# A chunked RWKV-7 recurrence on one core: operands of one product kind moved to the other partition half, and the product kinds paired on PE's quarters

## The chip, the cores and the metric

One core of a Trainium2 chip runs the whole program. The time is the device time of one execution in microseconds (us); the median of the runs of a kernel is compared. The core has five engines that are named here as the profile names them: PE (TensorE, matrix products; PEld is its weight load), DVE (VectorE), ACT (ScalarE), POOL (GpSimd) and SP (SyncE, which here only issues transfers). PE's array has 128 rows (the partitions that an operand is read from) and 128 columns (the partitions of PSUM that a result is written to). A product of two 64 x 64 operands uses one quarter of it: the row half is the partition half of its operands, the column half is the partition half of its result.

## The reference

The input is 512 tokens of width 1024. One layer is computed: an RMS norm, a bidirectional RWKV-7 token mixer, a residual, an RMS norm, an expert-choice SwiGLU mixture of 16 experts, a residual, and a final norm. The mixer, per head of width 64 and in both directions, is the recurrence

```
def step(state, inp):
    r_t, w_t, k_t, v_t, kk_t, a_t = inp
    sa = einsum('bhvk,bhk->bhv', state, kk_t)
    state = (state * w_t - sa[..., None] * (kk_t * a_t) + v_t[..., None] * k_t)
    return state, einsum('bhvk,bhk->bhv', state, r_t)
```

(broadcast axes left out), run once forward and once reversed over the 512 tokens for 16 heads; the two outputs are added. All values are float32.

## The kernel before, in words

The program has four stages: `mix_inputs` (norm, projections, decays), `recurrence`, `mix_output` (head norm, output projection, router) and `experts`. The change is in `recurrence` alone.

The recurrence is done in chunks of 64 tokens. A unit n (0 to 7) is one 128-token tile in one direction: even units go forward, odd ones backward, and a unit holds 2 chunks (q = 0, 1) of 16 heads. Heads are stored in pairs: e = 0 or 1 says which partition half of a buffer holds the head (`rows(e)`), c = 0 to 7 counts the pairs, and "slot" is 2c + u with u the chunk.

Within a unit PE works in two halves. The first computes, for each of the 32 head-chunks, the inverse of a 64 x 64 triangular matrix, from inverses of its 16 x 16 diagonal blocks, in two levels. A level is: a cross product of the scores SC with X (into banks pI), masked by DVE into W (`cross`, L1043); then the updates of X and of its transpose XT by products of XT and W, added by DVE (`add_to`, L1049). At the second level only XT is updated. All of these go through `fill` (L864 to L868), 16 products a call, with operands and result on the same half: e = 0 uses the quarter (0, 0), e = 1 the quarter (1, 1). `fill_with_values` (L885) is one fill in whose loop the value part of the first R is put as well (SC with UV), whose operands lie on rows(1 - e) and whose result lies on rows(e). `turn_keys` (L841) transposes keys in between.

The second half solves: R gets a value part (`sum_r`) and a state part (`sum_r_state`), ACT writes its negative RN (`negated_r`, L784), `solve_u` (L917) multiplies XT by RN, ACT and DVE copy U (`removed`), `sum_state` and `add_state` step the state S, and then the same follows for the second chunk, whose R needs the new state. `sum_y_state` and `sum_y` form the output. In the gaps stand the scores of unit n + 2 (`scores`, L837): four groups, each of which fills both banks pS, which DVE masks into SC (`masked`, L1036) before the next group may write them.

The order on PE and DVE is written out by hand in the two `for n in range(UNITS)` loops (L970, L1082). Engines wait for each other by semaphores that count up (FILLS is 10 fills a unit).

The diagonal blocks are inverted by POOL. For that the scores make a round trip through DRAM, which SP issues in order (L718 to L726): after the last mask of unit n + 2, `blocks` spills SC (L680) and, when that has landed, reads the diagonal blocks with one partition a block into NB (L684). `base` on POOL (L742) sets XB to the unit matrix (L756), does 15 elimination steps of two operations each, and writes the transpose (L765). `inverses` writes both to DRAM (L692) and loads X (a = 1) and XT (a = 0) from there (L700). The off-diagonal parts of these squares in DRAM are zero. In one turn of the loop SP first waits for y of unit n - 1, then issues `load_v(n + 1)`, `load_pair(n + 2)` (queries and keys for the scores), `inverses(n + 1)` and `blocks(n + 2)`.

A unit begins on PE with waits for both X and XT of that unit (L974). Unit 7 has the output gates ahead of it (`output_gates`, L951), and units 6 and 7 have no scores, as there is no unit n + 2.

Of the kernel before, what the change touches and what calls it, by code (L numbers as in the profile page):

```python
# [564 lines left out]
def recurrence(nc, io, scr, keep):  # L565
# [8 lines left out]
    with ExitStack() as ctx:  # L574
# [82 lines left out]
        def _(sp):  # L657
# [28 lines left out]
            def inverses(n):  # L686
# [50 lines left out]
        def _(pool):  # L737
# [4 lines left out]
            def base(n):  # L742
# [9 lines left out]
                pool.wait_ge(blocks_in, 16 * (n + 1))  # L752
# [3 lines left out]
                link(pool.tensor_copy(XB[:, 0].rearrange("p s t -> p (s t)"), con[:, C_EYE:C_EYE + BASE * BASE]))  # L756
                for k in range(BASE - 1):
# [66 lines left out]
        def _(pe):  # L824
# [39 lines left out]
            def fill(n, bank, g, lhsT, rhs):  # L864
                for j in range(DC):
                    for e in range(2):
                        mm = pe.matmul(pI[bank][rows(e), HEAD * j:HEAD * j + HEAD], lhsT(e, DC * g + j), rhs(e, DC * g + j), start=True, stop=True)
                mm.then_inc(inv_mm, 1)  # L868

            def scored(n):  # L870
                return lambda e, slot: SC[n % 3][rows(e), e, slot // 2, slot % 2, 0:HEAD]

            def of(buffer):
                return lambda e, slot: buffer[rows(e), slot, :]

            def sum_r(n, q):

                u = half(n, q)
                for c in range(DC):
                    for e in range(2):  # L880
                        mm = pe.matmul((pT[0], pI[0])[q][rows(e), HEAD * c:HEAD * c + HEAD], SC[n % 3][rows(1 - e), e, c, u, 0:HEAD],
                                       UV[n % 2][rows(1 - e), e, c, u, :], start=c == 0, stop=False, skip_group_check=True)
                mm.then_inc(r_part, 1)

            def fill_with_values(n):  # L885

                u = half(n, 0)
                for j in range(DC):
                    for e in range(2):
                        mm = pe.matmul(pI[1][rows(e), HEAD * j:HEAD * j + HEAD], scored(n)(e, DC + j), of(X)(e, DC + j), start=True, stop=True)  # L890
                        if j == DC - 1 and e:
                            mm.then_inc(inv_mm, 1)
                    for e in range(2):
                        mm = pe.matmul(pT[0][rows(e), HEAD * j:HEAD * j + HEAD], SC[n % 3][rows(1 - e), e, j, u, 0:HEAD],
                                       UV[n % 2][rows(1 - e), e, j, u, :], start=j == 0, stop=False, skip_group_check=True)
                mm.then_inc(r_part, 1)

            def sum_r_state(n, q):

                u = half(n, q)  # L900
                pe.wait_ge(r_part, 2 * n + q + 1)
                if q == 0 and n >= 2:
                    pe.wait_ge(state_ready, n - 1)
                for c in range(DC):
                    for e in range(2):
                        mm = pe.matmul((pT[0], pI[0])[q][rows(e), HEAD * c:HEAD * c + HEAD], QR[n % 3][rows(e), c, u, 0:HEAD],
                                       S[n % 2][q][rows(e), c, :], start=False, stop=True, skip_group_check=True)
                mm.then_inc(r_mm, 1)

            def solve_u(n, q):  # L910
                u = half(n, q)
                pe.wait_ge(r_ev, 2 * n + q + 1)
                for c in range(DC):
                    for e in range(2):
                        if q == 0 and e == 0 and c % 4 == 0:
                            pe.wait_ge(inv_ev, FILLS * n + 9 + c // 4)
# [876 lines left out]
```

## Time and profile before

| | us |
|---|---|
| three runs | 1561.09, 1561.3, 1561.9 (median 1561.3) |
| the profiled execution | 1561.45, its span 1559.6 |
| PE busy | 1451.3 (93%) |
| DVE busy | 502.2 (32%) |
| ACT busy | 243.4 (16%) |
| POOL busy | 180.3 (12%) |
| DMA | 495.07 MB, mean 317 GB/s |

The span is the time from the first to the last instruction; what lies around it makes the time. Busy time is the union of an engine's instructions. The ends of matrix products are modelled, so starts are read rather than ends. A product of float32 operands leaves two records (a transpose one). PEclk in a row is the share of full clock that was granted. "[1.17 <-DMA XT<-scratch_inverses]" at the end of a row is the idle time ahead of it on its engine, and what ended it.

### The profile page before, as it was taken

The page shows a single profiled execution, that of the slowest core. Times are in us where ns is not written, and L with a number is a line of the kernel's source. Part 1 is how long each engine was busy: PE and PEld are TensorE (multiplying, and loading weights), DVE is VectorE, ACT ScalarE, POOL GpSimd, SP SyncE. Part 2 cuts the span into 40 slices and gives each one's busy share as a digit, 9 for nine tenths or more (in the row PEclk, how much of TensorE's full clock was granted, in tenths as well). Part 3 has the DMA queues.
Part 4 walks back from the last instruction along what each step waited for, and adds up shares of the span by engine and source line. Part 5 has one row for each costly group of instructions (what it writes and reads, how often), then busy time and mean ns, then how long its engine had stood idle before and what let it go on. Part 6 is the DMA issues. An engine that isn't in the chain of part 4 may idle for free.

```text
span 1559.6 us, 25585 instructions
## 1 busy us (share of the span) xinstructions
PE 1451.3 (93%) x11276; PEld 721.6 (46%) x11276; DVE 502.2 (32%) x717; ACT 243.4 (16%) x399; POOL 180.3 (12%) x341
## 2 busy tenths in 40 slices
PE   7999979999889998999989989989989989989996
PEld 6344434888887654434324324324324324324332
DVE  7888932554554575001201201201201201201113
ACT  3455500111113221100000000000000000000002
POOL 1434622243223210000000000000000000000000
PEclk9999989999999999999999999999999999999998
DMA  8066576575656635799999999999999999999995
GB/s 279 24 172 178 166 266 176 102 182 125 153 135 170 238 147 216 300 428 427 431 428 432 430 429 433 430 428 432 430 430 435 429 429 434 430 427 434 421 425 215
DMA packets 198068, 495.07 MB, mean 317 GB/s; under 512 B 141360, under 2 KB 166960, under 8 KB 177504
## 3 DMA queue, kind: packets, MB, share of 16 engines
q1 hardware_dynamic: 197472, 491.88, 81.3%
q0 software_dynamic: 512, 1.93, 0.4%
q8 instruction: 69, 1.13, 0.3%
q14 instruction: 15, 0.12, 0.0%
HBM read 465.47 MB, written 28.33 MB: 317 GB/s over the span
## 4 chain that ended last, share of the span: by engine, by line
PE 44%; DMA 12%; DVE 2%; issue 1%; ACT 1%; DVEq 0%; SPq 0%
PE pD L1595 14%; PE pU L1565 11%; DMA ring<-in_exp_w_up 11%; PE pG L1565 9%; PE pG L1538 5%; PE pX L1526 4%; DMA ring<-in_exp_w_down 2%; DVE res L1713 1%; DVE scores_or_gates L1733 1%; PE pX L1576 1%; PE pD L1538 0%; ACT xin L1654 0%; PE pX L1614 0%; DVE res L1751 0%; ACT hidT L1671 0%
## 5 line engine op out<-in xcount | busy, mean ns | idle before, releaser
L1733 DVE TENSOR_TENSOR scores_or_gates<-scores_or_gates,pU 128x512 f32<-128x512 f32 x32 | 20.6, 684 | 737.7 <-PE pU L1565 737.7
L1565 PE MATMUL pU<-ring,xin 128*64 128x512 f32 x768 | 176.9, 616 | 26.6 <-DMA ring<-in_exp_w_up 26.6
L1565 PE MATMUL pG<-ring,xin 128*64 128x512 f32 x768 | 169.7, 594 | 6.4 <-DMA ring<-in_exp_w_gate 5.5
L1595 PE MATMUL pD<-ring,hidT 128*64 128x512 f32 x768 | 168.1, 593 | 2.3 <-ACT hidT L1671 2.1
L1565 PEld LDWEIGHTS pU<-ring,xin 128*64 128x64 f32 x768 | 55.8, 142 | 146.0 <-issue 106.5
L1538 PE MATMUL pG<-scores_or_gates 128*128 128x512 f32 x232 | 112.8, 618 | 3.4 <-DVE res L1713 1.9
L1595 PEld LDWEIGHTS pD<-ring,hidT 128*64 128x64 f32 x768 | 55.3, 137 | 108.2 <-issue 106.4
L1565 PEld LDWEIGHTS pG<-ring,xin 128*64 128x64 f32 x768 | 53.6, 137 | 110.3 <-issue 102.0
L1713 DVE TENSOR_TENSOR res<-res,pG 128x512 f32<-128x512 f32 x116 | 78.8, 687 | 43.7 <-PE pG L1538 43.6
L1538 PEld LDWEIGHTS pG<-scores_or_gates 128*128 128x128 f32 x232 | 37.0, 188 | 78.9 <-DVE res L1713 55.1
L1526 PEld LDWEIGHTS pX<-pick,y 128*128 128x128 f32 x512 | 60.9, 199 | 6.6 <-issue 4.2
L1526 PE MATMUL pX<-pick,y 128*128 128x128 f32 x512 | 61.3, 282 | 2.4 <-DVE pick L1703 2.4
L1313 PE MATMUL mo_ps<-lent_slot,turned_in 128*128 128x512 f32 x128 | 57.2, 604 | 0.7 <-ACT turned_in L1251 0.7
L465 PE MATMUL mi_ps<-y,lent_slot 128*128 128x512 f32 x128 | 57.1, 599 | 0.0
L1595 PE MATMUL pD<-lent_slot,hidT 128*64 128x512 f32 x256 | 56.7, 595 | 0.1
L1565 PE MATMUL pG<-lent_slot,xin 128*64 128x512 f32 x256 | 56.3, 592 | 0.0
L1565 PE MATMUL pU<-lent_slot,xin 128*64 128x512 f32 x256 | 56.3, 592 | 0.0
L465 PE MATMUL mi_ps<-scores_or_gates,lent_slot 128*128 128x512 f32 x128 | 56.2, 592 | 0.0
L1674 ACT ACTIVATE scores_or_gates<-pD 128x512 f32<-128x512 f32 x32 | 17.4, 594 | 215.9 <-PE pD L1595 215.9
L1654 ACT ACTIVATE xin<-pX 128x512 f32<-128x512 f32 x16 | 9.6, 597 | 262.3 <-PE pX L1526 262.3
L1671 ACT ACTIVATE hidT<-pX 128x512 f32<-128x512 f32 x32 | 18.2, 595 | 177.4 <-PE pX L1576 177.4
L859 PE MATMUL pT<-rows_or_scores,y 128*128 128x512 f32 x64 | 31.6, 648 | 11.1 <-PEq L188 11.1
(263 smaller groups left out, 1730.1 us busy)
## 6 DMA issues: line engine op xcount, KB each, us to landing
ring<-in_exp_w_down SPq DMA_DIRECT2D x18, 4096.0 KB, 25.8
ring<-in_exp_w_gate SPq DMA_DIRECT2D x18, 4096.0 KB, 31.5
ring<-in_exp_w_up SPq DMA_DIRECT2D x18, 4096.0 KB, 25.1
ring<-in_exp_w_gate SPq DMA_DIRECT2D x12, 2048.0 KB, 24.1
ring<-in_exp_w_up SPq DMA_DIRECT2D x12, 2048.0 KB, 19.1
ring<-in_exp_w_down SPq DMA_DIRECT2D x12, 2048.0 KB, 23.1
lent_slot<-in_exp_w_gate SPq DMA_DIRECT2D x6, 4096.0 KB, 28.7
lent_slot<-in_exp_w_down SPq DMA_DIRECT2D x6, 4096.0 KB, 30.8
```

The lines of the kernel that those rows point to most:

```text
L465: last = pe.matmul(ps[2 + m][:, :], w_ring[:, q % 2, m, k, P * (c % 2):P * (c % 2) + P], xm[(3 + m) % 2][:, k, :], start=k == 0, stop=k == ...
L859: mm = pe.matmul(pT[i % 2][:, :], y[:, :, :].rearrange("p t d -> p (t d)")[:, SEQ * k + P * t:SEQ * k + P * t + P], w_v[h][:, k, :], start ...
L1313: mm = pe.matmul(ps[4 + h][:, :], turned_in[:, c, :], w_out[:, c, HALF * h:HALF * h + HALF], start=c == 0, stop=c == DC - 1)
L1526: mm = pe.matmul(pX[g][:, P * c:P * c + P], h2[:, t, P * k:P * k + P], pick[:, t].rearrange("p e s -> p (e s)"), start=t == 0, stop=t == T ...
L1538: pe.matmul(banks[u % len(banks)][:, :], scatter[:, e, P * t:P * t + P], yexp[:, HALF * h:HALF * h + HALF], start=True, stop=True).then_in ...
L1565: mm = pe.matmul(psum[f // 2][HEAD * s:HEAD * s + HEAD, :], xin[:, k, e, :], w[:, FF * r + HALF * f:FF * r + HALF * f + HALF], start=k == ...
L1576: mm = pe.transpose(pX[j][:, P * c:P * c + P], features, ident)
L1595: mm = pe.matmul(pD[h][HEAD * s:HEAD * s + HEAD, :], hidT[:, j, c, HEAD * s:HEAD * s + HEAD], w[:, k, HALF * h:HALF * h + HALF], start=j = ...
L1671: act.activation(hidT[:, j].rearrange("p c s -> p (c s)"), pX[j][:, :], ACT.Copy).then_inc(hid_ev, 1)
L1674: act.activation(yexp[:, HALF * h:HALF * h + HALF], pD[h][:, :], ACT.Copy).then_inc(down_ev, 1)
L1713: dve.tensor_tensor(cols, cols, banks[u % len(banks)][:, :], ALU.add).then_inc(scat_add, 1)
L1733: dve.tensor_tensor(hid[:, j, :], silu[:, j, :], pU[j][:, :], ALU.mult).then_inc(hid_done, 1)
```

## The change

X stays where it was, head e on rows(e); XT is loaded on rows(1 - e). Cross products (`crossed`) take their operands from rows(e) and write their result to rows(1 - e), so that W lies on rows(1 - e), like XT. R is summed on rows(1 - e), so that RN lies there too. The kinds of product then fall on two pairs of quarters: cross products, the update of X, the state part of R and the solve have operands and result on different halves; the update of XT and the value part of R have them on the same half. Loops now alternate a pair of one kind with a pair of the other where both are to be done: `cross_with_values`, `update_both` (X and XT at the first level), `update_with_state` (XT at the second level; the state part of the first R is in it), and `solve_with_values` (the first solve; the value part of the second R is in it). `sum_y_state(n, 0)` stands ahead of the solve, the score groups begin right behind it, and the waits for X and XT are apart. DVE's order follows. SP issues the pair ahead of V; POOL sets the unit matrix ahead of its wait for the blocks.

```diff
@@ SP
-                        sp.dma_start(dst[rows(e), :, :], square("inverses", a, e)).then_inc(base_in[a], 16)
+                        sp.dma_start(dst[rows(e if a else 1 - e), :, :], square("inverses", a, e)).then_inc(base_in[a], 16)
...
-                load_v(n + 1)
                 if n and n + 2 < UNITS:
                     load_pair(n + 2)
+                load_v(n + 1)
                 inverses(n + 1)
@@ POOL
-                pool.wait_ge(blocks_in, 16 * (n + 1))
                 if n:
                     for a in range(2):
                         pool.wait_ge(base_out[a], 16 * n)
                 link(pool.tensor_copy(XB[:, 0].rearrange("p s t -> p (s t)"), con[:, C_EYE:C_EYE + BASE * BASE]))
+                pool.wait_ge(blocks_in, 16 * (n + 1))
@@ PE, the new helpers
+            def crossed(n, bank, e, j, slot):
+                return pe.matmul(pI[bank][rows(1 - e), HEAD * j:HEAD * j + HEAD], scored(n, e, slot), X[rows(e), slot, :], start=True, stop=True)
+
+            def turned_update(n, bank, e, j, slot):
+                return pe.matmul(pI[bank][rows(1 - e), HEAD * j:HEAD * j + HEAD], W[rows(1 - e), slot, :], XT[n % 2][rows(1 - e), slot, :],
+                                 start=True, stop=True)
...
+            def values_of_r(n, q, c, e):
                 u = half(n, q)
+                return pe.matmul((pT[0], pI[0])[q][rows(1 - e), HEAD * c:HEAD * c + HEAD], SC[n % 3][rows(1 - e), e, c, u, 0:HEAD],
+                                 UV[n % 2][rows(1 - e), e, c, u, :], start=c == 0, stop=False, skip_group_check=True)
...
+            def update_both(n, g):
+
+                for j in range(DC):
+                    slot = DC * g + j
+                    for e in range(2):
+                        mm = pe.matmul(pI[2 + g][rows(e), HEAD * j:HEAD * j + HEAD], XT[n % 2][rows(1 - e), slot, :], W[rows(1 - e), slot, :],
+                                       start=True, stop=True)
+                        if j == DC - 1 and e:
+                            mm.then_inc(inv_mm, 1)
+                    for e in range(2):
+                        mm = turned_update(n, g, e, j, slot)
+                mm.then_inc(inv_mm, 1)
+
+            def state_of_r(n, q, c, e):
                 u = half(n, q)
+                return pe.matmul((pT[0], pI[0])[q][rows(1 - e), HEAD * c:HEAD * c + HEAD], QR[n % 3][rows(e), c, u, 0:HEAD],
+                                 S[n % 2][q][rows(e), c, :], start=False, stop=True, skip_group_check=True)
+
+            def update_with_state(n, g):
...
+                for j in range(DC):
+                    for e in range(2):
+                        mm = turned_update(n, g, e, j, DC * g + j)
+                        if j == DC - 1 and e:
+                            mm.then_inc(inv_mm, 1)
+                    if j % 2 == 0:
+                        for e in range(2):
+                            state = state_of_r(n, 0, 4 * g + j // 2, e)
...
+            def solved(n, q, c, e):
+                return pe.matmul(pT[1 - q][rows(e), HEAD * c:HEAD * c + HEAD], XT[n % 2][rows(1 - e), 2 * c + half(n, q), :], RN[rows(1 - e), c, :],
+                                 start=True, stop=True)
+
+            def solve_with_values(n):
+                pe.wait_ge(r_ev, 2 * n + 1)
+                for c in range(DC):
+                    if c % 4 == 0:
+                        pe.wait_ge(inv_ev, FILLS * n + 9 + c // 4)
+                    for e in range(2):
+                        mm = solved(n, 0, c, e)
...
+                    for e in range(2):
+                        mm = values_of_r(n, 1, c, e)
+                mm.then_inc(r_part, 1)
@@ PE, the order of a unit
-                for a in range(2):
-                    pe.wait_ge(base_in[a], 32 * (n + 1))
+                pe.wait_ge(base_in[1], 32 * (n + 1))
...
-                fill_with_values(n)
+                cross_with_values(n)
+                pe.wait_ge(base_in[0], 32 * (n + 1))
                 for g in range(2):
...
-                    fill(n, 2 + g, g, of(XT[n % 2]), of(W))
-                    fill(n, g, g, of(W), of(XT[n % 2]))
+                    update_both(n, g)
                     turn_keys(n, (2 * g, 2 * g + 1))
-                sum_r_state(n, 0)
                 for g in range(2):
                     pe.wait_ge(inv_ev, FILLS * n + 3 + 2 * g)
-                    fill(n, 2 + g, g, scored(n), of(X))
+                    cross_fill(n, 2 + g, g)
                 for g in range(2):
                     pe.wait_ge(inv_ev, FILLS * n + 7 + g)
-                    fill(n, g, g, of(W), of(XT[n % 2]))
+                    update_with_state(n, g)
+                sum_y_state(n, 0)
                 if n:
                     pe.wait_ge(s_ev, steps_summed(n - 1))
-                solve_u(n, 0)
-                sum_r(n, 1)
+                solve_with_values(n)
+                if ahead:
+                    scores(n + 2, 0)
                 for e in range(2):
                     pe.wait_ge(u_ev[e], 2 * n + 1)
                 pe.wait_ge(tk_ev, 4 * (n + 1))
                 sum_state(n, 0)
-                sum_y_state(n, 0)
-                pe.wait_ge(s_ev, steps_summed(n - 1) + 1 if n else 1)
-                sum_r_state(n, 1)
-                if ahead:
-                    scores(n + 2, 0)
-                sum_y_state(n, 1)
                 if ahead:
                     scores(n + 2, 1)
-                solve_u(n, 1)
+                pe.wait_ge(s_ev, steps_summed(n - 1) + 1 if n else 1)
+                sum_r_state(n)
                 if ahead:
                     scores(n + 2, 2)
+                solve_second(n)
+                if ahead:
+                    scores(n + 2, 3)
+                sum_y_state(n, 1)
                 for e in range(2):
                     pe.wait_ge(u_ev[e], 2 * n + 2)
                 if ahead:
                     sum_state(n, 1)
-                    scores(n + 2, 3)
                 sum_y(n, 0)
                 sum_y(n, 1)
@@ DVE
                 removed(n, 0)
+                if ahead:
+                    masked(n + 2, 0)
                 add_state(n, 0)
...
                 if ahead:
-                    masked(n + 2, 0)
                     masked(n + 2, 1)
+                    masked(n + 2, 2)
                 removed(n, 1)
                 if ahead:
-                    masked(n + 2, 2)
+                    masked(n + 2, 3)
                     add_state(n, 1)
-                    masked(n + 2, 3)
```

## Rows read from the trace of the kernel before

**Rows 1.** Busy time by stage: us; each engine's busy time (instructions); granted clock; DMA share; GB/s.

```profile
274.77:522.88 248.11, 226.50 (x6096) 206.53 (x6096) 127.81 (x194) 43.27 (x75) 69.43 (x226) 0.98 0.59 139
...
620.74:1559.60 938.86, 885.53 (x4032) 345.47 (x4032) 127.36 (x196) 78.83 (x142) 0.00 (x0) 0.98 0.97 414
```

**Rows 2.** PE in order of time, unit 1: start, us, line, tiles, records, [idle before].

```profile
304.63 1.09 PE L867 MATMUL pI<-X,rows_or_scores 64*64 64x64 f32 x30
...
305.61 0.22 PE L890 MATMUL pI<-X,rows_or_scores 64*64 64x64 f32 x1
...
306.49 0.22 PE L890 MATMUL pI<-X,rows_or_scores 64*64 64x64 f32 x2
...
306.89 1.15 PE L867 MATMUL pI<-W,XT 64*64 64x64 f32 x32 [0.18 <-DVE W L1043]
307.88 1.10 PE L867 MATMUL pI<-XT,W 64*64 64x64 f32 x32
...
326.57 1.16 PE L837 MATMUL pS<-lent_slot 64*128 64x128 f32 x16 [0.37 <-DVE SC L1036]
...
329.10 1.16 PE L837 MATMUL pS<-lent_slot 64*128 64x128 f32 x16 [0.30 <-DVE SC L1036]
...
332.73 2.09 PE L940 MATMUL pI<-UV,rows_or_scores 128*64 128x64 f32 x64
334.75 1.09 PE L867 MATMUL pI<-X,scores_or_gates 64*64 64x64 f32 x30
```

**Rows 3.** VectorE in order of time, a mask in unit 1.

```profile
327.76 1.29 DVE L1036 TENSOR_TENSOR SC<-pS,con 128x512 f32<-128x512 f32 x2 [1.25 <-PE pS L837]
```

**Rows 4.** Transfers in order of their issue on SP: start, us of issuing, line.

```profile
296.67 2.15 SPq L700 DMA_DIRECT2D XT<-scratch_inverses  x2
304.03 1.92 SPq L680 DMA_DIRECT2D scratch_blocks<-scores_or_gates  x2
308.51 0.37 SPq L684 DMA_DIRECT2D NB<-scratch_blocks  x1
...
327.86 2.42 SPq L700 DMA_DIRECT2D XT<-scratch_inverses  x2
...
367.07 1.31 SPq L680 DMA_DIRECT2D scratch_blocks<-rows_or_scores  x2
...
394.16 3.49 SPq L700 DMA_DIRECT2D XT<-scratch_inverses  x2
...
458.32 1.51 SPq L700 DMA_DIRECT2D XT<-scratch_inverses  x2
462.09 1.31 SPq L680 DMA_DIRECT2D scratch_blocks<-rows_or_scores  x2
...
487.45 2.04 SPq L700 DMA_DIRECT2D XT<-scratch_inverses  x2
```

**Rows 5.** PE in order of time, the first products of units 4 and 6.

```profile
401.00 1.54 PE L867 MATMUL pI<-X,rows_or_scores 64*64 64x64 f32 x30 [2.98 <-DMA XT<-scratch_inverses]
...
463.92 1.09 PE L867 MATMUL pI<-X,SC 64*64 64x64 f32 x30 [1.17 <-DMA XT<-scratch_inverses]
```

**Rows 6.** GpSimd in order of time, where one inversion begins.

```profile
311.57 0.40 POOL L756 COPY XB<-con 128x256 f32<-128x256 f32 x1 [21.05 <-DMA NB<-scratch_blocks]
312.05 0.22 POOL L761 TENSOR_TENSOR step_sum<-NB,XB 128x15 f32<-128x15 f32 x1
```

**Rows 7.** Transfers by line in the recurrence: count, KB each, us from issue to landing.

```profile
lent_slot<-scratch_keys SPq DMA_DIRECT2D x3, 1024.0 KB, 8.0
```

**Rows 8.** Busy time by stretch: a stall, what followed; output gates; unit 7.

```profile
350.27:352.27 2.00, 0.00 (x1) 0.13 (x1) 0.00 (x0) 0.00 (x0) 1.53 (x7) 1.00 0.27 104
352.27:357.00 4.73, 4.72 (x98) 4.54 (x99) 0.69 (x1) 0.12 (x1) 1.52 (x5) 0.64 0.36 39
...
487.12:495.82 8.70, 7.85 (x20) 2.61 (x17) 6.18 (x8) 6.21 (x10) 0.00 (x0) 1.00 0.89 156
495.82:522.88 27.06, 24.00 (x689) 22.66 (x688) 12.01 (x16) 5.25 (x9) 4.24 (x2) 0.94 0.53 205
```

More of the change, by code:

```diff
@@ L862, in project_v, with scored @@
                     mm.then_inc(v_mm, 1)
-            def fill(n, bank, g, lhsT, rhs):
+            def scored(n, e, slot):
+                return SC[n % 3][rows(e), e, slot // 2, slot % 2, 0:HEAD]
+            def crossed(n, bank, e, j, slot):
[3 more added lines that the diff above has]
+                                 start=True, stop=True)
@@ L865, in fill, with cross_fill @@
+            def cross_fill(n, bank, g):
                 for j in range(DC):
                     for e in range(2):
-                        mm = pe.matmul(pI[bank][rows(e), HEAD * j:HEAD * j + HEAD], lhsT(e, DC * g + j), rhs(e, DC * g + j), start=True, stop=True)
+                        mm = crossed(n, bank, e, j, DC * g + j)
                 mm.then_inc(inv_mm, 1)
[L870 to L874, printed above, removed]
@@ L888, in fill_with_values, with cross_with_values @@
+            def cross_with_values(n):
                 for j in range(DC):
                     for e in range(2):
-                        mm = pe.matmul(pI[1][rows(e), HEAD * j:HEAD * j + HEAD], scored(n)(e, DC + j), of(X)(e, DC + j), start=True, stop=True)
+                        mm = crossed(n, 1, e, j, DC + j)
                         if j == DC - 1 and e:
@@ L893, in fill_with_values @@
                     for e in range(2):
-                        mm = pe.matmul(pT[0][rows(e), HEAD * j:HEAD * j + HEAD], SC[n % 3][rows(1 - e), e, j, u, 0:HEAD],
-                                       UV[n % 2][rows(1 - e), e, j, u, :], start=j == 0, stop=False, skip_group_check=True)
+                        mm = values_of_r(n, 0, j, e)
                 mm.then_inc(r_part, 1)
-            def sum_r_state(n, q):
-                u = half(n, q)
-                pe.wait_ge(r_part, 2 * n + q + 1)
-                if q == 0 and n >= 2:
-                    pe.wait_ge(state_ready, n - 1)
+            def update_both(n, g):
[9 more added lines that the diff above has]
+                mm.then_inc(inv_mm, 1)
@@ L904, in sum_r_state @@
+            def sum_r_state(n):
+                pe.wait_ge(r_part, 2 * n + 2)
                 for c in range(DC):
                     for e in range(2):
-                        mm = pe.matmul((pT[0], pI[0])[q][rows(e), HEAD * c:HEAD * c + HEAD], QR[n % 3][rows(e), c, u, 0:HEAD],
-                                       S[n % 2][q][rows(e), c, :], start=False, stop=True, skip_group_check=True)
+                        mm = state_of_r(n, 1, c, e)
                 mm.then_inc(r_mm, 1)
-            def solve_u(n, q):
-                u = half(n, q)
-                pe.wait_ge(r_ev, 2 * n + q + 1)
+            def solved(n, q, c, e):
+                return pe.matmul(pT[1 - q][rows(e), HEAD * c:HEAD * c + HEAD], XT[n % 2][rows(1 - e), 2 * c + half(n, q), :], RN[rows(1 - e), c, :],
+                                 start=True, stop=True)
@@ L913, in solve_u, with solve_second @@
+            def solve_second(n):
+                pe.wait_ge(r_ev, 2 * n + 2)
                 for c in range(DC):
                     for e in range(2):
-                        if q == 0 and e == 0 and c % 4 == 0:
-                            pe.wait_ge(inv_ev, FILLS * n + 9 + c // 4)
-                        mm = pe.matmul(pT[1 - q][rows(e), HEAD * c:HEAD * c + HEAD], XT[n % 2][rows(e), 2 * c + u, :], RN[rows(e), c, :],
-                                       start=True, stop=True)
+                        mm = solved(n, 1, c, e)
```

18 lines of the change are left out of this document (9 added, 9 removed).

## The prediction

> **What bounds the kernel now.** I read the profile from the outside in: time by stage, PE's order of time in one undisturbed unit, then the transfer queue, and only then PE's waits.
>
> By stage, the recurrence takes 248.11 us of the span, and after it the expert stage keeps the DMA engines 0.97 busy for 938.86 us [rows 1]. The loads of both later stages are issued as those stages begin or as their own buffers come free, so an earlier end of the recurrence should move everything behind it by the same amount. The gain is therefore read in the recurrence alone.
>
> Inside it, unit 1 runs from 304.63 to 334.75, 30.12 us, and PE is hardly ever idle [rows 2]. But PE is busy on half of its array. A row "x32" is 16 products (each leaves two records) and takes 0.99 us to the next start (306.89 to 307.88): both products of a pair sit on one diagonal of PE's quarters, and the next pair needs the same two quarters. Where two kinds share a loop (L890 with L894, 32 products, 64 records) the stretch from 305.61 to 306.49 holds nearly all of them: four quarters at work, twice the rate. The second half of a unit goes by another rhythm: four score groups start 2.53 us apart (326.57, 329.10), since VectorE masks each in 1.29 us before PE may overwrite the banks [rows 2, 3].
>
> Beside PE runs a serial loop on SP, GpSimd and the DMA engines: spill the masked scores of unit n+2 (L680), read the diagonal blocks back (L684), invert them on GpSimd, write the inverses (L692), load X and XT (L700), then the next unit's spill, because SP issues in order. From a spill's issue to the end of the last XT issue it takes 26.25 us (304.03 to 330.28), 30.58 (367.07 to 397.65) and 27.40 (462.09 to 489.49); the six of them average 28.0 [rows 4]. The unit's 30 to 33 us hide this loop nearly, not wholly: units 4 and 6 begin with waits of 2.98 and 1.17 us for XT [rows 5].
>
> **The change part by part.**
>
> *Four quarters instead of two.* Per unit three places change. The two updates of X and XT at the first level (four fills, 4 x 0.99 us) become two mixed loops, 2 x 0.99: minus 2.0. The state part of R, 0.99 us by itself today, goes into the second level's update: minus 1.0. The first solve and the value part of the second R, 2 x 0.99, become one mixed loop: minus 1.0. Together 4.0 us of PE in each of 8 units. The two plain cross fills of the second level and the first one stay unmixed.
>
> *Order in the unit.* From the same rows I walk a unit: cross fills 2.0; wait for W about 0.2 as today; two mixed updates and two key transposes 4.0; two cross fills 2.0; two updates with state 2.0; y's state part 1.0, moved here so that ScalarE's negated R and VectorE's last two additions (0.69 each) finish under it; mixed solve 1.0. That is 12.1. Then four score groups at about 2.6, with state sum, R, second solve each in a masking gap: the fourth ends at 12.1 + 3 x 2.6 + 1.1 = 21.0; y's state part 1.0, state sum 1.1, y 2.0: about 25.2 in place of 30.1. The moved waits have something behind them: sum_state now waits for U with the first score group ahead of it instead of the value part; the second solve's R is hidden by score group 2. In units 6 and 7, without scores, these covers are absent, so only 2.2 of the 4.0 us remains there (removed, add_state and negated R, about 0.95 each with their hand-overs, stand on the path).
>
> *Scores earlier.* The last mask of unit n+2 now ends near 22.6 of 25.2 us, 2.6 before the unit's end; today it ends at about the end. So the spill no longer waits for the scores; it waits for SP to finish the preceding X and XT.
>
> *GpSimd.* The copy of the unit matrix, 0.40 us (311.57) and 0.48 to the next start (312.05), moves ahead of the wait for the blocks: 0.5 us out of every turn of the loop [rows 6].
>
> *SP's order.* The pair load (two transfers of 1 MB; the later one lands 8.0 us after its issue [rows 7]) is issued ahead of the four V loads, so the next scores get their operands some 3 us earlier; they need this, as they start 12 us into a unit. The V loads land later, but are read only in the next unit. What is behind the diagonal read now is the pair, not V; I take no cost. *XT on the other half, waited for separately*: the same bytes in as many transfers; X alone starts a unit, XT is needed 2.0 us later.
>
> **The sum.** PE's unit of 25.2 is shorter than the loop, 28.0 - 0.5 = 27.5, so the loop sets the pace. Spill 2 can go when SP has issued XT of unit 1: 298.82 - 0.5, say 298.4 (the masks would allow 297.8) instead of 304.03. Five turns more: spill 7 at 298.4 + 5 x 27.5 = 435.9 instead of 462.09 [rows 4]. XT was in use 3.35 and 4.09 us after its last issue ended (397.65 to 401.00, 459.83 to 463.92) [rows 4, 5], so unit 6 can begin near 435.9 + 3.7 - 2.0 = 437.6, where it began at 463.92. It takes 23.20 - 2.2 = 21.0, to 458.6; the output gates 8.70 as now, to 467.3; unit 7 takes 27.06 - 2.2 = 24.9, to 492.2, against 522.88 [rows 8]. That is 30.7 us earlier. I take off 2 us: PE's own stalls with no releaser, and the low clock behind them (0.64 of full, that is mostly at 1.2 GHz, from 352.27 to 357.00 after PE had done nothing from 350.27 to 352.27 [rows 8]), are partly hidden in the 2.3 us that PE has over per unit, partly not. So 28.7: the profiled execution's 1561.45 (span 1559.6) becomes 1532.8; the runs' median lies 0.15 below that execution: 1533.
>
> **The rivals.**
>
> *A. Two at a time stays.* If the new mixtures did not share the array, the 4.0 us stay, the unit is about 29.2, and PE, not the loop, sets the pace. Six units took 463.92 - 274.8 = 189.1, which is 8.4 more than 6 x 30.12; without the two XT waits (4.15) 4.3 of stalls and low clock are left. So unit 6 would begin at 274.8 + 6 x 29.2 + 4.3 = 454.3, 9.6 earlier; units 6 and 7 gain nothing: 1552. For it: the orders of quarters are new. Against it: today's mixed loop runs at double rate with each of its two banks written from both row halves.
> The Trainium skill, "TensorEngine Tiling (Array Packing)", section "Restrictions and Gotchas", says that different row tiles cannot access one PSUM bank at the same time; by that rule the pairs of the mixed loops, whose two products write one bank from different row tiles, would go one after another, and the time would be this rival's. Rows 2 speak against it: 64 records in 0.9 us with exactly such pairs.
>
> *B. The loop runs at its best.* Were each turn like the fastest, 26.25 - 0.5 = 25.75, PE would set the pace: spill 7 at 298.4 + 5 x 25.75 = 427.2, 8.7 us earlier than in my sum: 1524.
>
> *C. The transfers collide: slower.* The diagonal read is 2048 pieces of 64 bytes by the code, and 2 MB are now issued right behind it. It takes some 3.1 us today (308.51 to GpSimd's copy at 311.57) [rows 4, 6]; if it had to share the engines with the pair, it would land with it, 8.0 and the 1 us between the issues, some 9 us after its own issue: 6 us on each turn, 33.5, and the spill right behind XT costs another 0.5 to 1. Five turns at 34.5 put spill 7 at 470.9; behind its own diagonal read there is no pair, so XT comes 28.0 + 3.7 later, unit 7 begins at 500.6 and ends, after 24.9, at 525.5, 2.6 later than today, and with the 2 us of stalls 4.6: 1566. It decides from a turn of about 34 on. Against it: today the four V transfers are issued right behind the same read, and it lands in 3.1 us all the same.
>
> **How the numbers follow.** The forecast 0.75, A 0.07, B 0.08, C 0.05, something between A and the forecast (the loop a microsecond or more longer, by contention from spills right behind XT) 0.05. The likeliest one's own range is 1526 to 1541: turns a microsecond either way over five to six turns, and 0 to 4 us of stalls. The range over the cases, 1522 to 1549, takes in B and the middle case. About 0.2%, 3 us, is what tells from no change: A, B and the forecast are faster; C is slower; of A I count 0.03 as the same, since the lost covers may eat its 9 us. Faster 0.92, same 0.03, slower 0.05.
>
> **What would show it.** Right: mixed update loops of 32 products in about 1.0 us (at lines of the update and the solve); spills 27 to 28 us apart, each within 0.2 us after the last XT issue instead of after a mask; units starting with a wait for X or XT of 1 to 2 us and 27.5 us apart; unit 7's gates near 458.6. Wrong: update loops of 2 us (A); spills waiting on masks or units without a wait at their start (B); the read of the diagonal blocks taking over 6 us (C). The forecast fails if the loop's transfers change their length, since six turns of it carry the whole sum.

## The result, and the profile of the changed kernel

The changed kernel takes 1551.74 us (median of 5 runs, 1550.53 to 1552.64) against 1561.09 us (1557.63 to 1561.9): a ratio of 0.9952, 95% interval 0.9937 to 0.9966. Its profiled span is 1549.8 us. The sign of the prediction came true, its size did not: 9 us were gained where 28 were forecast, and 1551.7 lies above the range of 1522 to 1549.

Busy time by stretch in the changed kernel, with the columns of [rows 1]: the recurrence, then units 1 to 6, the output gates and unit 7.

```profile
272.90:512.97 240.07, 200.17 (x6096) 179.85 (x6096) 126.74 (x194) 43.28 (x75) 68.98 (x225) 0.96 0.64 144
...
300.47:330.85 30.38, 25.04 (x790) 22.78 (x784) 16.61 (x26) 4.55 (x8) 9.25 (x32) 1.00 0.70 158
330.85:361.63 30.78, 25.91 (x788) 23.98 (x784) 16.59 (x26) 4.54 (x8) 9.35 (x32) 0.94 0.70 152
361.63:391.40 29.77, 25.63 (x788) 23.90 (x784) 16.51 (x26) 4.54 (x8) 9.25 (x32) 0.94 0.71 158
391.40:421.40 30.00, 24.62 (x790) 22.46 (x786) 16.51 (x26) 4.55 (x8) 9.36 (x32) 1.00 0.72 157
421.40:453.30 31.90, 26.93 (x788) 25.01 (x786) 16.51 (x26) 4.54 (x8) 9.25 (x32) 0.89 0.71 147
453.30:475.91 22.61, 19.02 (x691) 17.65 (x689) 10.76 (x17) 4.54 (x8) 8.95 (x31) 1.00 0.32 55
475.91:484.60 8.69, 7.84 (x19) 2.60 (x16) 6.17 (x8) 6.21 (x10) 0.00 (x0) 1.00 0.79 132
484.60:512.97 28.37, 20.77 (x689) 19.00 (x688) 11.84 (x16) 5.25 (x9) 4.24 (x2) 0.94 0.53 205
```

PE's busy time in the recurrence fell by 26.3 us (226.50 to 200.17, [rows 1]), but its length by only 8.0. PE is now idle for some 5 us in a unit in which it is busy for 25. The waits of PE in units 1 to 5 say on what (line, releaser: us in total, times, longest):

```profile
PE pI L871 <- issue: 6.1, 3, 3.0
PE pI L868 <- issue: 5.7, 2, 3.1
PE pI L901 <- issue: 3.3, 7, 1.2
PE pT L911 <- issue: 2.6, 1, 2.6
PE pS L837 <- DVE rows_or_scores L1076: 1.9, 6, 0.4
PE pS L837 <- DVE SC L1076: 1.9, 6, 0.4
PE pI L882 <- issue: 1.1, 1, 1.1
PE pI L976 <- issue: 1.0, 1, 1.0
```

"issue" means that PE waited for nothing that the profile shows. That is 19.8 us in five units, 4.0 a unit; the kernel before has 4.4 us in the same five units. No unit waits for X or XT any more. Unit 3 in PE's order of time (L901 and L871 are the two updates, L868 a cross product, L850 a key transpose, L911 the state part of R):

```profile
361.63 1.09 PE L868 MATMUL pI<-X,SC 64*64 64x64 f32 x30
...
363.94 0.27 PE L901 MATMUL pI<-W,XT 64*64 64x64 f32 x2 [0.23 <-issue]
...
365.04 1.09 PE L850 MATMUL pS<-con,lent_slot 128*128 128x128 f32 x8
...
370.28 0.28 PE L871 MATMUL pI<-XT,W 64*64 64x64 f32 x4
373.51 0.27 PE L871 MATMUL pI<-XT,W 64*64 64x64 f32 x2 [2.95 <-issue]
...
386.33 1.16 PE L837 MATMUL pS<-lent_slot 64*128 64x128 f32 x16 [0.30 <-DVE scores_or_gates L1076]
...
391.45 0.27 PE L868 MATMUL pI<-X,rows_or_scores 64*64 64x64 f32 x2
```

The mixed update loop, 32 products, runs from 363.94 to 365.04: two kinds in 1.1 us, which took 2 x 0.99 before [rows 2]. But in the middle of a later mixed loop, that of the second level's update with the state part of R, between two products of one line that wait for no semaphore, PE stands still for 2.95 us. The cause shows in the transfers. In this kernel the pair is issued at 364.07 and 365.27. Two stretches of the queues around the stall (packets, MB, share of 16 engines):

```profile
q1 hardware_dynamic: 2383, 1.90, 85.5%
...
q8 instruction: 1, 0.02, 2.1%
```

The first line is all that moved from 363.65 to 370.95: data alone. The second is of 370.95 to 374.00. The queue of kind "instruction" carries PE's own program: packets of 16 KB, one for every 252 to 259 PE and PEld instructions in the recurrence of every run. While the pair moved, no such packet came for 7.4 us. All of them from 330 to 435 us, read packet by packet from the trace, beside PE's stalls of 0.6 us and more that have no releaser:

```
16 KB packet starts   330.03 334.85 342.02 345.62 349.53 353.64 359.75 363.59 370.98 374.67 378.32
                      383.79 388.94 393.11 400.74 404.51 408.45 412.81 418.91 423.35 430.75 434.75
stall, from..to       336.19..337.26  341.58..344.29  370.56..373.51  400.08..403.14  406.23..407.23
                      424.66..425.83  430.60..433.22
packet landed         335.77          343.00          372.01          401.65          405.79
                      424.31          431.73
```

Each stall ends 1.3 to 1.5 us after a packet has landed, and each of the long ones stands behind a space of 7.2 to 7.6 us between packets, which is where the pair moves. The stall of the kernel before [rows 8] has the same form: packet 350.03 to 351.00, PE on again at 352.27.

That PE had run out of instructions can be counted. Between the ends of two such stalls that follow each other, the trace has 256, 1024, 256, 1536, 1536, 256, 1024 and 256 PE and PEld instructions (the sequencer's included) from 313.81 to 433.22: always a multiple of 256. The same holds for all stalls of 0.6 us and more from 276 us to the end of the recurrence in all thirteen kernels of this document. So a stall stands where one block of 256 ends and the next has not come. Counted back from there, PE began the block that ended in the stall of 370.56 at 366.36, and the packet with the next one started 4.6 us later, after 1.7 MB of data had moved. In the five long stalls of units 1 to 5 (2.6 to 3.1 us) this start comes 4.6 to 4.9 us after PE began the block; in the four of about 1 us, with 0.02 to 0.23 MB moved in between, it comes after 1.2 to 1.9.

The Trainium skill, "Runtime: NRT & Kernel Launch", section "Instruction fetch mechanics", says that an engine's instruction memory is refilled in blocks of 256 instructions through a DMA queue of its own, and that this is "mostly hidden". The blocks agree with the packets here; hidden it is not, at 4.0 us a unit.

### The profile page after: what moved, and what is told of

It reads as the page before. It is cut to its first block, busy times and chain, and to the rows that moved or that the text cites. A ratio compares the mean times of both kernels' runs of the same rounds, so it can differ in the third digit from the quotient of the medians.

```text
span 1549.8 us, 25578 instructions
## 1 busy us (share of the span) xinstructions
PE 1423.3 (92%) x11276; PEld 694.8 (45%) x11276; DVE 503.5 (32%) x717; ACT 243.6 (16%) x399; POOL 179.3 (12%) x341
## 4 chain that ended last, share of the span: by engine, by line
PE 44%; DMA 12%; DVE 2%; issue 1%; ACT 1%; DVEq 0%; SPq 0%
PE pD L1636 14%; PE pU L1606 11%; DMA ring<-in_exp_w_up 11%; PE pG L1606 9%; PE pG L1579 5%; PE pX L1567 4%; DMA ring<-in_exp_w_down 2%; DVE res L1754 1%; DVE scores_or_gates L1774 1%; PE pX L1617 1%; PE pD L1579 0%; ACT xin L1695 0%; PE pX L1655 0%; DVE res L1792 0%; ACT hidT L1712 0%
## 5 line engine op out<-in xcount | busy, mean ns | idle before, releaser
L871 PE MATMUL pI<-XT,W 64*64 64x64 f32 x1024 | 41.1, 233 | 8.1 <-issue 8.1
L761 POOL TENSOR_TENSOR step_sum<-NB,XB 128x15 f32<-128x15 f32 (+7 forms) x120 | 32.4, 270 | 130.8 <-DMA NB<-scratch_blocks 122.0
## 6 DMA issues: line engine op xcount, KB each, us to landing
ring<-in_exp_w_gate SPq DMA_DIRECT2D x12, 2048.0 KB, 24.5
lent_slot<-in_exp_w_gate SPq DMA_DIRECT2D x6, 4096.0 KB, 28.7
lent_slot<-in_exp_w_down SPq DMA_DIRECT2D x6, 4096.0 KB, 30.9
```

Of the source, the lines that this page charges most:

```text
L761: link(pool.tensor_tensor(step_sum[:, 0:h, 0:w], NB[:, on, r:r + 1].to_broadcast([P, h, w]), XB[:, 0, r:r + 1, cols].to_broadcast([P, h, w ...
L871: return pe.matmul(pI[bank][rows(1 - e), HEAD * j:HEAD * j + HEAD], W[rows(1 - e), slot, :], XT[n % 2][rows(1 - e), slot, :], start=True, ...
```

## The experiments

Two theories stood against each other. **Starved fetch**: PE's instructions arrive too late, since the mixed loops use 256 of them in about 2 us and since the 2 MB of the pair delay the next packet. **Loop**: the pace is set by the serial loop on SP, GpSimd and the DMA engines, as the prediction had it. A table of all runs first. "Unit" is the mean distance of the starts of units 1 to 6; "stall" the idle time of PE without a releaser in it, "clock" what the low clock took at most, (1 - granted clock) x length, both per unit; these three come from one profiled execution of each kernel. Each ratio is to runs of the kernel before made together with that kernel's (their medians are 1558.2 to 1561.1 us), so kernels are compared by the ratios rather than by the medians.

| kernel | median us | ratio to before (95%) | unit | stall | clock |
|---|---|---|---|---|---|
| before | 1561.1 | | 31.9 | 0.9 | 0.7 |
| after | 1551.7 | 0.9952 (0.9937 to 0.9966) | 30.6 | 4.0 | 1.4 |
| e1 pair thin | 1544.9 | 0.9899 (0.9869 to 0.993) | 28.7 | 2.3 | 0 |
| e2 pair in pieces | 1556.5 | 0.9985 (0.997 to 1.0001) | 30.9 | 4.3 | 1.0 |
| e3 V first | 1555.6 | 0.998 (0.9963 to 0.9997) | 30.9 | 3.9 | 1.7 |
| e4 unmixed | 1555.4 | 0.9975 (0.9959 to 0.9992) | 30.8 | 2.4 | 0.3 |
| e5 before, pair thin | 1556.0 | 0.9977 (0.9962 to 0.9991) | 30.8 | 0.1 | 0.3 |
| e6 short base | 1551.6 | 0.9948 (0.993 to 0.9966) | 30.6 | 4.3 | 0.7 |
| e7 thin and short | 1534.0 | 0.9838 (0.9822 to 0.9855) | 27.5 | 1.9 | 0 |
| e8 moved | 1568.2 | 1.0062 (1.0045 to 1.0078) | 32.3 | 2.1 | 1.7 |
| e9 moved, ScalarE spills | 1576.0 | 1.011 (1.0087 to 1.0132) | 34.0 | 2.0 | 2.8 |
| e10 no values | 1552.3 | 0.9955 (0.9933 to 0.9977) | 29.9 | 3.5 | 1.4 |
| e12 V between | 1553.1 | 0.9962 (0.9948 to 0.9976) | 31.3 | 4.7 | 1.4 |

**e1: take the traffic away.** From unit 2 on the pair's loads shrink from 2 MB to 256 KB and go into a buffer that nothing reads; the units use the queries and keys of units 0 and 1.

```diff
+                at = slice(n, n + 1) if n >= 2 else slice(0, DC)
+                k = 2 if n >= 2 else n
-                sp.dma_start(QR[n % 3][:, :, :, :]...
+                sp.dma_start(QR[k][:, at, :, :]...
```

> The changed kernel, but from unit 2 on a pair load moves 256 KB in place of 2 MB into a buffer that nobody reads, and the units work on the queries and keys of units 0 and 1 (the output is not the reference's). Theory 'starved fetch': PE stands still because its next 16 KB of instructions wait behind the pair's packets, and the mixed loops use up what is fetched twice as fast. Then the stalls with no releaser of over 1 us in units 1 to 5 go, units begin 26 to 28 us apart, and the time is 1530 to 1538. Rival 'issue rate': the mixed loops outrun the fetch whatever else moves: the stalls stay, 1547 or more. Rival 'loop': the stalls go, but the loop through SP and GpSimd keeps the units 30 us apart, 1549 to 1553.

In units 1 to 5 the stalls near 3 us are gone (the longest is 1.5), and with them the low clock; 2.3 us a unit in pieces of about 1 remain. So the pair's traffic is the cause of the long ones; for the short ones the rival 'issue rate' has it right, they stay. (In unit 7, where no pair moves, a stall of 3.28 us stands in both kernels, just behind the issue of the output weights' load at 484.77, in e1 at 478.50: it need not be the pair.) The time missed the expectation, since something else took over. SP's issues in e1:

```profile
326.90 2.71 SPq L702 DMA_DIRECT2D XT<-scratch_inverses  x2
330.26 2.33 SPq L682 DMA_DIRECT2D scratch_blocks<-SC  x2
335.55 0.37 SPq L686 DMA_DIRECT2D NB<-scratch_blocks  x1
...
356.15 1.29 SPq L702 DMA_DIRECT2D XT<-scratch_inverses  x2
357.64 2.46 SPq L682 DMA_DIRECT2D scratch_blocks<-rows_or_scores  x2
```

From 330.26 on, the five spills follow the XT issue by 0.1 to 0.7 us. Three of them (330.26, 357.64, 386.37) also start at the end of a mask, so PE and the loop are level there; the last two (416.26, 445.43) wait for SP alone, and units 5 and 6 begin with 3.0 us of waiting for X. So here the loop does come to set the pace, from unit 5 on. From a spill's issue to the end of the last XT issue it takes 28.5 us (mean of five turns; 28.2 in the changed kernel), where the sum had 27.5. The diagonal read is issued 6.0 us after the spill (mean of six, as 330.26 to 335.55), 5.1 in the kernel before. That this comes of standing right behind XT is not shown: the one spill of the kernel before that did so, at 397.75, took 5.2.

**e6: shorten the loop instead.** GpSimd does 7 of the 15 elimination steps.

```diff
-                for k in range(BASE - 1):
+                for k in range(7):
```

> The changed kernel with 7 of the 15 elimination steps on GpSimd (the blocks' inverses are left unfinished), so that the turn of the loop through SP and GpSimd is some 5 us shorter. Theory 'fetch': PE's instructions set the pace of the changed kernel (its units begin without a wait), so a shorter loop brings nothing: a ratio to before of 0.992 to 0.996. Rival 'loop': the turns of 28 to 29 us still count: six units gain 2 us or more each, ratio 0.988 or less.

The spills now start 5.7 to 8.4 us after the XT issue has ended (0.4 to 4.5 in the changed kernel), and the time is that of the changed kernel: its loop is not what bounds it. PE is, with its stalls.

**e7: both.** The edits of e1 and e6 together.

> Both covers taken away: thin pair loads (256 KB into a buffer that nobody reads; units work on the queries and keys of units 0 and 1) and 7 of 15 elimination steps. 'Fetch and loop, one behind the other': with the pair's traffic gone the loop of 28 to 29 us bound the thin-pair kernel; without it PE's 25.2 us a unit and some 1 to 1.5 us of fetch waits are left, so units begin 26 to 27 us apart, ratio to before 0.979 to 0.984. If the loop was not what held the thin-pair kernel: ratio near its 0.990.

Units 1 to 6 start 26.3 to 28.6 us apart, none waits for X or XT, and the time is 1534, about that of the forecast. That it is so near is chance: the unit of 27.5 us is here 25.6 without stalls and 1.9 of stalls, not a loop of 27.5. But the forecast's walk over the array was sound, and two things stand between it and the changed kernel: the stalls, and behind them the loop. Neither alone gives the gain. Of the 9.9 us between the profiled spans of e1 and e7 (1543.5 and 1533.6), the trace of e1 shows 6.4 as waits on the loop: 3.0 for X, 0.9 for XT in unit 6, and 2.5 in unit 0, where PE waits for ScalarE and ScalarE for a store that SP issues behind the loop's transfers. Most of the rest lies in shorter stalls.

**e5: the kernel before without the traffic.** The edit of e1, in the kernel before.

> The kernel before with the same thin pair loads (the output is not the reference's). 'Starved fetch': it loses only the stalls that it had in units 2, 3 and 5 (2.0, 0.5, 1.35 us) and the low clock behind the first: 1555 to 1558, so that the change is worth some 20 us without the traffic. 'Issue rate': no stall of the kernel before comes from a mixed loop, so they stay: 1560 to 1562. 'Loop': 1558 to 1562.

PE's waits in units 1 to 5 of it:

```profile
PE pI L869 <- DMA XT<-scratch_inverses: 5.5, 3, 2.9
...
PE pI L869 <- issue: 0.2, 1, 0.2
```

As expected: its stalls go from 4.4 us to 0.2 in five units. So the pair delayed PE's instructions in the kernel before as well, but loops that use them at half the rate seldom ran out. The change did not bring the delay; it used up what had covered it.

**e4: the order of the changed kernel, its loops unmixed.** In the updates and in the first solve, one kind follows the other.

```diff
-                        if j == DC - 1 and e:
-                            mm.then_inc(inv_mm, 1)
+                mm.then_inc(inv_mm, 1)
+                for j in range(DC):
+                    slot = DC * g + j
                     for e in range(2):
                         mm = turned_update(n, g, e, j, slot)
```

> The changed kernel with its order, halves and waits, but the kinds of the first updates, the second updates and the first solve one after the other in place of pair by pair (the loop of cross products and values stays mixed, as it was before). It prices the mixing. 'Starved fetch': PE pays 4 us a unit more in products and gets most of it back in shorter stalls: 1552 to 1558. 'Loop': 1550 to 1553, as the mixing was never on the path. If the mixing brings its full 4 us a unit: above 1575.

Two update kinds now take 1.8 us between starts instead of 1.1. A unit without its stalls and clock loss is 28.1 us (30.8 - 2.4 - 0.3), against 25.2 (30.6 - 4.0 - 1.4) when mixed. But the whole unit is only 0.2 shorter when mixed and the run 3.6 us (0.23%): of the 2.9 us that mixing saves on the array, 1.6 come back as stalls and 1.0 as low clock. (The intervals of the two runs overlap, so their difference is at the edge of what can be told.)

**e10: fewer instructions.** The value part of R is left out, 32 of PE's products (128 of its instructions) in each unit.

> The changed kernel without the value part of R (2 x 16 products a unit; R is left with its state part, so the output is not the reference's). In the loops that lose them a product of the other kind still runs in each step, so by the quarters PE's array time is the same; what goes is 128 of PE's some 1600 instructions a unit. Theory 'fetch': PE gets 256 instructions per 3.4 us or more, so a unit's stalls fall by about 1.7 us; six units are 1 to 2 us shorter, ratio to before 0.987 to 0.992. Rival 'array' (the stall is contention between the quarters, or the pair's writes to memory against PE's reads): nothing changes but a shorter burst, 0.994 to 0.997.

The stalls fell by 0.5 us a unit, not by the expected 1.7, and the ratio, 0.9955, lies in the range of the rival 'array'. As a count of instructions alone the theory had the wrong size. The rival is not borne out either: the long stalls stood where the pair moves, each ending 1.3 to 1.7 us after a packet as before and a multiple of 256 instructions after the one ahead of it, and a contention of quarters or of memory would not keep to such multiples. In the whole program PE and PEld have 1024 instructions fewer, and the queue 65 packets in place of 69: one less for each 256.

**e2 and e12: give the packet a gap.** e2 issues the pair as eight transfers of 256 KB. e12 puts the four V transfers between queries and keys.

```diff
-                    load_pair(n + 2)
+                    load_queries(n + 2)
                 load_v(n + 1)
+                if n and n + 2 < UNITS:
+                    load_keys(n + 2)
```

> The changed kernel with each of the pair's two transfers issued as four of 256 KB (same bytes, pieces of 2 KB and 1 KB a partition in place of 8 KB and 4 KB). 'Starved fetch': if the fetch waits for the packet that its DMA engine is at, it gets in four times as soon; the stalls fall under 1.5 us and the time to 1538 to 1546. If it waits for the whole pair, the stalls stay near 3 us and the time at 1550 to 1553. 'Issue rate': no difference, 1550 to 1553.

> The changed kernel, with SP issuing the 1 MB of queries, then the four V transfers (1 MB), then the 1 MB of keys, in place of queries, keys, V. Same bytes, same transfers. Two theories of PE's stalls. 'Starved fetch, with a gap': PE's next 16 KB of instructions gets through once the first 1 MB has passed, so the stalls shrink from 4.0 us a unit to about 2; ratio to the kernel before 0.988 to 0.993. 'The fetch waits out all the traffic': the same 3 MB are issued in one go, the fetches stay some 7 us apart and the stalls stay near 4 us; ratio 0.994 to 0.998. Either way, if the first score group comes to wait for the keys, that wait shows at its line and the ratio goes above 0.997.

Neither helps. The stalls are split into more and mostly shorter ones, but their sum is no less (4.3 and 4.7 us a unit), and e2's time lies in none of the expected ranges. A packet does not wait out all the traffic that has been issued: in e2 those behind the pair's traffic start 2.2 to 4.0 us after PE began the block before (4.6 to 4.9 in the changed kernel), while later pieces still move (the packet of 371.27, with pieces landing up to 377.91). But the traffic now meets two blocks of a unit in place of one.

**e3: SP's old order.** V ahead of the pair again.

```diff
+                load_v(n + 1)
                 if n and n + 2 < UNITS:
                     load_pair(n + 2)
-                load_v(n + 1)
                 inverses(n + 1)
```

> The changed kernel with SP's old order, V ahead of the pair. The pair then lands some 3 us later, when the unit is 15 us old and the first score group (12 us) waits for it. 'Fetch': the pair's traffic now meets the end of the mixed loops and the first score group instead of the second level; the stall falls to 1 to 2 us, but the wait for the pair takes its place: ratio 0.994 to 0.998. If the order of the loads were worth what I put on it (nothing), the same as the changed kernel, 0.993 to 0.996. If the wait comes on top of the stall: above 0.999.

The long stalls move from the updates to y's state part and the solve, their sum stays (3.9 us a unit; a fall to 1 to 2 was expected), and two score groups wait for keys, 0.9 and 0.5 us. SP's new order is worth some 0.3% in the changed kernel; the two intervals just touch.

**e8 and e9: move the traffic to PE's second half.** Its unmixed half uses instructions more slowly. e8 leaves the queries and issues V and the keys of unit n + 3 once the first solve is done; e9 also takes the spill and the diagonal read to ScalarE's queue.

```diff
-                    load_pair(n + 2)
+                    load_queries(n + 2)
+                sp.wait_ge(u_mm, 2 * n + 1)
                 load_v(n + 1)
+                if n + 3 < UNITS:
+                    sp.wait_ge(tk_mm, 4 * (n + 1))
+                    load_keys(n + 3)
                 inverses(n + 1)
```

> The changed kernel with only the queries (1 MB) loaded at a unit's start; V and the keys (of unit n+3, whose buffer is free once unit n has transposed its keys) are issued behind the first solve, where score groups ask for fewer instructions. All bytes are the same and the output stays the reference's. 'Fetch': the 3 us stall of a unit falls to 1 to 1.5 us and the loop takes over: ratio 0.988 to 0.992, like the thin-pair kernel. If the stall comes from any large transfer in flight: it moves to the second half of the unit, ratio 0.994 to 0.997. If the keys now in flight delay the write of the inverses, the loop grows: ratio above 0.997.

> As the kernel with the moved loads, and the spill of the scores and the read of the diagonal blocks are issued from ScalarE's queue, behind its last copy of U, so that they no longer stand behind SP's loads of X and XT. 'Loop by SP's order': the turn falls apart into two that overlap, units 26.5 to 27.5 us apart, ratio 0.979 to 0.986. 'Loop by the transfers themselves': GpSimd and the DMA engines are as long as before, ratio as the kernel with the moved loads. ScalarE's wait for the spill lies ahead of its key copies of the next unit; if these come late, the units get longer: above 0.992.

PE's longest wait of units 1 to 5 in e8:

```profile
PE pI L875 <- DMA X<-scratch_inverses: 19.0, 5, 4.7
```

The stalls halve, but units 1 to 5 now begin with 3.1 to 4.7 us of waiting for X: the inverses queue behind V and keys (from the issue of their write to that of X's load it takes 7.6 us, 359.53 to 367.13; in the changed kernel 3.3, 378.32 to 381.58). That makes it 0.6% slower than the kernel before. e9, with the spill off SP's queue, is slower still: its units 1 to 5 begin with 4.7 to 6.1 us of waiting for X. Its expectation failed, and why the loop did not fall apart into two turns that overlap is open. This is akin to rival C's mechanism, a transfer of megabytes in the loop's way; but it needed this order, in front of the inverses, to appear. No run beat the changed kernel except those that leave work out.

## Why the prediction was wrong, step by step

**The array: held.** A unit of the changed kernel without its stalls and its clock loss is 25.9, 25.2, 24.9, 25.4 and 24.5 us (units 1 to 5), mean 25.2, which is the walk of the prediction. Its parts were a little off against each other: mixing is worth 2.9 of the 4.0 us (e4, where the unmixed order was already shorter than that of before), the order more than it was given. Rival A's time, 1552, came out, but not its mechanism: loops of 32 products take 1.1 us, not 2. The rule of the Trainium skill that stood beside it ("TensorEngine Tiling (Array Packing)", section "Restrictions and Gotchas") is not borne out by these loops: each pair of an update writes one bank from both row halves, in the same 1.1 us.

**The scores: held.** The last mask of unit 3 starts at 387.52 and ends 1.29 later, 2.6 us before the unit does (391.45), as predicted. VectorE's row in the changed kernel:

```profile
387.52 1.29 DVE L1076 TENSOR_TENSOR scores_or_gates<-pS,con 128x512 f32<-128x512 f32 x2 [0.52 <-PE pS L837]
```

And SP's issues around it (L700 XT, L680 a spill, L684 the diagonal read):

```profile
354.32 2.64 SPq L700 DMA_DIRECT2D XT<-scratch_inverses  x2
359.02 1.31 SPq L680 DMA_DIRECT2D scratch_blocks<-rows_or_scores  x2
363.59 0.36 SPq L684 DMA_DIRECT2D NB<-scratch_blocks  x1
...
383.08 3.61 SPq L700 DMA_DIRECT2D XT<-scratch_inverses  x2
388.84 2.29 SPq L680 DMA_DIRECT2D scratch_blocks<-scores_or_gates  x2
```

**The loop sets the pace: failed, in the order of things.** The spill of 388.84 comes at the end of a mask (387.52 + 1.29), 2.1 us after the last XT issue ended (383.08 + 3.61 = 386.69). That is the sign that the prediction named as wrong: spills waiting on masks, units without a wait at their start. The loop waits for PE. Its own turn was a little off too: 28.2 us here and 28.5 in e1, from a spill's issue to the end of the last XT issue, not 27.5. The sign was B's, but not for B's reason, which did not add up as it stood: a loop of 25.75 us would still have been longer than PE's 25.2.

**The 2 us taken off for PE's own stalls and the low clock: the step that failed.** It was one allowance for the whole recurrence. Measured are 20 us of stalls and 6.8 us of low clock in five units alone, against 4.4 and 3.4 before. The clock stands at 0.50 (1.2 GHz, the lower of its two levels) from 374.4 to 377.8, behind the stall of 2.95 us, and it falls so at a stall in units 2, 3, 5 and 7; not in units 1 and 4, with stalls as long. Of the 5.4 us a unit the predicted slack, 27.5 - 25.2, covers 2.3; the remaining 3.1, in five units, are some 15 us, and unit 6 begins at 453.3 where 437.6 was forecast, 15.7 later. Unit 6 took 22.6 instead of 21.0 (a stall of 1.0 in it) and unit 7 28.4 instead of 24.9 (a stall of 3.28 and the low clock behind it). 15.7 + 1.6 + 3.5 = 20.8, less the 2 already allowed, is 18.8: but for 0.1 the distance from 1533 to 1551.7.

The allowance took the stalls of before as a property of the kernel. They were the first sign of a supply near its limit: PE's blocks of instructions. The prediction had the row in hand (a stall of 2.00 us with nothing to wait for, [rows 8]) and did not ask what had landed 1.3 us before its end, nor what four quarters, which use instructions at twice the rate, would make of it.

**GpSimd and the diagonal read: held.** GpSimd in the changed kernel starts at once, the copy of the unit matrix lying before the wait, 3.5 us after the read's issue at 363.59, against 3.1 before [rows 4, 6] (over seven turns the means are 3.5 and 3.4); C's 9 us did not come.

```profile
367.11 0.22 POOL L761 TENSOR_TENSOR step_sum<-NB,XB 128x15 f32<-128x15 f32 x1 [12.38 <-DMA NB<-scratch_blocks]
```

**The tail: held.** The recurrence ends 9.9 us earlier (522.88 to 512.97), the first product of the next stage too (524.67 to 514.76), and the span is 9.8 shorter.

## What to carry to other kernels

An idle PE without a releaser is a cause not yet looked up: put the starts of the 16 KB instruction packets beside it, and count the instructions from one stall to the next, before giving it an allowance. A change that lets PE use small products faster also raises its demand for instructions, and a large load issued beside such a stretch then costs PE time without any wait on that load; count the instructions per microsecond of a stretch and ask what else moves there. And where two covers lie one behind the other (here stalls and loop), taking one away shows only the distance to the next.

## What the runs showed of the hardware that was not expected

In the recurrence two 16 KB packets of PE's instructions were never less than 3.31 us apart, in any of the runs, while a mixed loop used 256 instructions in about 2 us and an unmixed one in about 3.9. At the stalls with the pair thin (units 1 to 5 of e1 and e7), the packet with the next block starts 1.0 to 1.9 us after PE began the block before it, takes 0.9 to 1.5 us, and PE goes on 1.3 to 1.7 us after it landed: 3.6 to 4.8 us in all, for blocks that PE used up in 2.4 to 3.8. That is where the stalls of 1.9 to 2.3 us a unit lie that remain there, so about half of the 4.0 goes to the pair's traffic and the rest to this turn from block to block. While the pair moved, the packet started 4.6 to 4.9 us after PE began the block, and 7.0 to 7.6 us after the packet before. (The space between packets alone says little: where PE uses few instructions, spaces as long stand without that traffic and without a stall, up to 7.77 us in e5.) Over the 128 stalls of 0.6 us and more in all thirteen kernels, from 276 us to the end of the recurrence, PE went on 1.23 to 1.73 us after a packet landed. What holds the packet back under traffic (the queue, the engines or the memory), and why it does not start earlier without, is open; no run here tells them apart, and an order that gives the packets room without delaying X was not found.
